# Token tiles 4 to 7 asked for one modulation product earlier, and the first norm of the last layer beside the down products before it

**Trace summary.** One profiled execution on the slowest core, in us unless ns is written; L12 is line 12 of the kernel. 1 busy time (PEld: TensorE's weight loads), 2 busy tenths in 40 slices (PEclk: granted clock), 3 DMA queues, 4 the chain that ended last, 5 costly groups with the idle time before them and its releaser, 6 DMA issues.

```text
span 2926.8 us, 48193 instructions; the slowest of 8 cores (2916.9 to 2926.8 us)
## 1 busy us (share of the span) xinstructions
PE 2661.6 (91%) x15732; PEld 1447.3 (49%) x15732; DVE 1696.1 (58%) x2827; ACT 1683.6 (58%) x2255; POOL 820.0 (28%) x768
## 2 busy tenths in 40 slices
PE   3889999999999998888889999999977999868998
PEld 2443333356666664434444666676643444443444
DVE  4464222269738935757775894687245771465751
ACT  1568999756526614679983663564255540584430
POOL 2321000015514524343330442343100442101440
PEclk6999999999999999999999999999988999989999
DMA  9300643137695682032233568678716568142565
GB/s 163 73 1 8 94 58 44 17 35 81 62 92 61 72 87 32 1 44 30 30 44 41 63 72 85 95 125 94 106 39 72 64 72 93 41 57 29 73 67 100
DMA packets 347081, 184.10 MB, mean 63 GB/s; under 512 B 144132, under 2 KB 341716, under 8 KB 346838
## 3 DMA queue, kind: packets, MB, share of 16 engines
q0 software_dynamic: 324640, 151.40, 46.1%
q1 hardware_dynamic: 22198, 29.61, 3.0%
HBM read 316.65 MB, written 15.73 MB: 114 GB/s over the span
## 4 chain that ended last, share of the span: by engine, by line
PE 70%; ACT 13%; DVE 7%; issue 6%; DMA 2%; POOL 2%; SPq 1%; ACTq 0%; DVEq 0%; POOLq 0%
PE psall L1201 42%; PE psall L1478 14%; ACT PT L1583 6%; PE psall L1298 4%; ACT PT L1590 4%; PE psall L1409 2%; PE psall L1428 2%; PE psall L1310 1%; PE psall L1371 1%; DMA ring<-w_down 1%; POOL tF L2108 1%; PE psall L1389 1%; PE psall L1446 1%; ACT tF L1540 1%; PE psall L1261 1%
## 5 line engine op out<-in xcount | busy, mean ns | idle before, releaser
L1201 PE MATMUL psall<-h,ring 128*128 128x343 bf16 (+2 forms) x5632 | 929.3, 327 | 12.1 <-ACT h L1626 12.1
L1201 PEld LDWEIGHTS psall<-h,ring 128*128 128x128 bf16 x5632 | 548.6, 97 | 387.4 <-issue 18.6
L1634 ACT ACTIVATE zt<-psall,cwT 128x341 f32<-128x341 f32 (+2 forms) x616 | 441.1, 716 | 414.1 <-PE psall L1201 287.1
L2131 POOL TENSOR_TENSOR actT<-zt,zt 128x341 bf16<-128x341 f32 (+2 forms) x308 | 344.8, 1119 | 575.3 <-ACT zt L1641 476.3
L1478 PE MATMUL psall<-actT,ring 128*128 128x341 bf16 (+2 forms) x2816 | 467.7, 327 | 3.6 <-DMA ring<-w_down 3.6
L2002 DVE SCALAR_TENSOR_TENSOR zt<-psall,cwT,zt 128x341 f32<-128x341 f32 (+2 forms) x616 | 411.7, 668 | 84.4 <-ACT zt L1634 82.7
L2004 DVE SCALAR_TENSOR_TENSOR zt<-psall,cwT,zt 128x341 f32<-128x341 f32 (+2 forms) x616 | 415.8, 675 | 66.8 <-DVE zt L2002 3.7
L1583 ACT ACTIVATE PT<-psall,negB 128x1536 bf16<-128x1536 f32 (+1 forms) x272 | 362.0, 1423 | 29.8 <-PE psall L1409 27.6
L1478 PEld LDWEIGHTS psall<-actT,ring 128*128 128x128 bf16 x2816 | 274.9, 98 | 192.8 <-issue 7.0
L2008 DVE SCALAR_TENSOR_TENSOR xT<-psall,modT,xT 128x342 f32<-128x342 f32 (+1 forms) x128 | 78.8, 617 | 342.4 <-PE psall L1478 342.2
L1590 ACT ACTIVATE PT<-psall,negB 128x1024 bf16<-128x1024 f32 (+1 forms) x183 | 229.0, 1302 | 25.9 <-PE psall L1371 19.5
(11 more groups left out here) (218 smaller groups left out, 2900.8 us busy)
## 6 DMA issues: line engine op xcount, KB each, us to landing
ring<-w_up POOLq DMA_DIRECT2D x132, 512.0 KB, 9.7
ring<-w_down POOLq DMA_DIRECT2D x48, 704.0 KB, 10.9
ring<-w_mod POOLq DMA_DIRECT2D x24, 1024.0 KB, 10.9
ys<-xst SPq DMA_DIRECT2D x16, 512.0 KB, 2.8
ring<-w_in_even POOLq DMA_DIRECT2D x6, 1024.0 KB, 13.2
ring<-w_in_odd POOLq DMA_DIRECT2D x6, 1024.0 KB, 10.3
xst<-xs SPq DMA_DIRECT2D x8, 512.0 KB, 10.2
QA<-xs SPq DMA_DIRECT2D x8, 512.0 KB, 5.5
```

The source lines that it names most:

```text
L1201: last = mm(out, lhsT=l, rhs=r, start=(i == 0), stop=(i == len(pairs) - 1))
L1634: ac(out=zt(st, s["x"])[:, 0:ln], in_=bank5(s["m"])[:, 1:1 + ln] if st.S else pair(s["m"]), func=AF.Identity, bias=cwT[:, st.L, 3, jc:jc + ...
L2131: g.tensor_tensor(out=b["actT"][:, s["j"], s["at"]:s["at"] + ln], in0=zt(s["st"], s["xa"])[:, 0:ln], in1=zt(s["st"], s["x"])[:, 0:ln], op= ...
```

**Starting point.**

- time, median of 3 runs: 2932.58 us (lowest 2931.83)
- the profiled execution's own time: 2928.28 us
- its span on the slowest core: 2926.8 us (cores 2916.9 to 2926.8)
- TensorE matmul busy: 2661.6 us, 91%
- VectorE / ScalarE / GpSimd busy: 1696.1 / 1683.6 / 820.0 us
- chain that ended last: TensorE 70%, ScalarE 13%, VectorE 7%, issue 6%, DMA 2%
- down products of P layer 0 on that chain: 51.38 us for 238 matmuls

**Task.**

```python
for layer in range(2):
    mod = split(silu(cond) @ w_mod[layer] + b_mod[layer], 6)
    h = rms_norm(x) * (1 + mod[1]) + mod[0]
    # layer 0: q, k, v and a spatial gate; layer 1: q, k, v with sinks
    x = x + mod[2] * mixer(h, w_in, w_out)
    h = rms_norm(x) * (1 + mod[4]) + mod[3]
    z = depthwise_conv3(h @ w_up[layer])
    a, g = split(z, 2)
    x = x + mod[5] * ((a * silu(g)) @ w_down[layer])
```

**Modification.** Two edits to the planner. The requests for tiles 4 to 7 wait for the third modulation product, no longer for the fourth. In P layer 0's FFN, psq of a chunk follows the residual add of that chunk's first half (tokens 0 to 511), on ScalarE for all eight chunks; pmm of a chunk follows the next chunk's down products; the last two pmm and prs follow the last down product, ahead of the barrier. Only the eight ph stay behind the barrier. The step head (VectorE copies of the shift vector) moves ahead of the down products.

```diff
-    tiles = [fetch("S", t, t - 4, tiles[t - 4], [("p_mod", o.count["mod"] - 1)]) for t in range(4, 8)]
+    tiles = [fetch("S", t, t - 4, tiles[t - 4], [("p_mod", o.count["mod"] - 2)]) for t in range(4, 8)]
...
             if not S and L == 1:
-                o.add("head", st=st, dep=())
-                for _ in prep(st, 0, 8):
-                    pass
+                for c in range(KC):
+                    o.add("ph", c=c, **ahead_norm)
...
+                ahead_norm = None
+                if not S and follows:
+                    n = o.num("ada")
+                    o.blocks[(follows.grp, follows.L, 0)] = n
+                    ahead_norm = dict(n=n, st=follows, t0=0, blk=0, hb=0, dep=())
+                    squares = []
+                    o.add("head", st=follows, dep=[("g_z", lastfin[0])])
                 for co in range(KC):
...
                     for dn in halves:
                         o.add("dn", **dn)
                         step_gens(active, 2)
+                    if ahead_norm:
+                        if co:
+                            o.add("pmm", c=co - 1, x=squares[-1], eng="a", **ahead_norm)
+                        x, xf = o.tile("pq", 4, ("p_ada", (ahead_norm["n"], co)))
+                        squares.append(x)
+                        o.add("psq", c=co, x=x, xf=xf, eng="a", **{**ahead_norm, "dep": [("g_z", lastfin[0]), ("d_dn", halves[0]["n"])]})
+                if ahead_norm:
+                    o.add("pmm", c=KC - 1, x=squares[-1], eng="a", **ahead_norm)
+                    o.add("prs", **ahead_norm)
```

**Predicted.** TensorE is busy for 91% of the span, but the change acts on two waits on the chain that sets the end. 8.3 + 5.1 = 13.4 us, 2932.6 - 13.4 = 2919 us, range 2912 to 2928.

**After the run.** Change in run time: -0.44%.

The kernel after took 2917.27 us in the median of five runs (2916.32 to 2920.71), the kernel before 2932.58 us in five runs beside them. The ratio is 0.9956, interval 0.9943 to 0.9968: faster by 0.44%, or 2932.58 x 0.0044 = 12.9 us. The medians differ by 15.3 us; the ratio gives less, as it compares the fast executions alone and leaves out two slow ones of the kernel before, 3093.53 and 3187.72 us.

A forecast was written before the change was run, and what follows sets the result against it.

The forecast's parts named there:

- The two places: Stretches where TensorE waits on the chain setting the end: the kernel's start (8.3 us) and the step into the last layer (5.1).
- The gain at the start: At the kernel's start, earlier requests for token tiles 4 to 7 were to save 8.3 us.
- the gain at the last layer's start: At the step into the last layer, squares and sums beside the down products were to save 5.1 us net.
- The requests move up by 8.6 us: At the start, requests for tiles 4 to 7 go out behind the third modulation product, 8.6 us earlier.
- The tiles take about as long as before, so 8.3 us are kept: At the start, tiles beside weights move at 272 GB/s, so 8.3 of the 8.6 us are kept.
- The weights still arrive in time: At the start, key and query weights slow down but land by about 61, before the barrier's new place at 65.
- The opposite case, weights starved past 74 us: Start gains nothing as weights land after 74; sums wait for ScalarE about 1 us at each of eight chunks: 2936 us.
- 6.6 us go between the last residual add and the first normalized chunk: Step into the last layer: 10.1 us falls to 3.5 (two sums, table load, Ln, Exp, barrier), so 6.6 go.
- The sums cost 1.5 us among the down products; net 5.1: Before the last layer: seven sums at 0.22 us between down products cost 1.5 us, leaving 5.1 us net.
- The sum, 13.4 us: Whole kernel: 8.3 us at the start plus 5.1 us at the step into the last layer.
- the first term: At the kernel's start: the 8.3 us counted as kept from the earlier requests for tiles 4 to 7.

**Why the prediction was right, and where it was not.**

The forecast was 2919 us in a range of 2912 to 2928, and 2917.27 was measured. The two places and their mechanisms were right. The gain at the start was sized too large, and the gain at the last layer's start reached the stage's attention by another way than forecast.

The main cause: two waits on the path were shortened, and by the traces the larger gain is at the start, 6.7 us against a net 5.1. With tiles 4 to 7 asked for behind the third modulation product, the first bias product came 22.3 us after that product in place of 29.0, 6.7 us sooner (means of the eight cores). With the first norm's squares, sums, Ln and Exp put ahead of the barrier, the first query of the last layer was stored 23.96 us after the last residual add in place of 29.55, 5.6 us sooner, and its attention began 6.4 us sooner (77.20 in place of 83.61), for 1.3 us more among the down products. With the requests alone changed, the first interval was 22.2 and 21.5 us in two runs and the second stayed at 29.8 and 29.6. With the norm alone changed, the second was 23.6 and 23.5 and the first stayed at 28.9 and 28.5. The parts do not touch each other. The ratios of the parts are too wide to place their shares: the requests alone gave 0.9956 (0.9913 to 0.9999) and 0.9991 (0.9973 to 1.001), the norm alone 1.0001 (0.996 to 1.0042). The spans of the cores on dies where all four had a mean granted clock of at least 0.966 do place them: 5.8 and 6.3 us less with the requests alone, 5.5 and 6.7 less with the norm alone, each good to about 1 us. So both parts count for about 6 us.

1. *The requests move up by 8.6 us.* Right: from 9.70 to 1.16 us after the start of the third product, 8.5 us.

2. *The tiles take about as long as before, so 8.3 us are kept.* This is the step that failed, a term sized too large by 1.6 us: 6.7 were kept. From the first request to the last tile's transposes it took 17.7 us in place of 16.3, and from there to the bias 3.41 in place of 3.06. The forecast carried the old flight and a rate of 272 GB/s over to a new place, where the same tiles and weights moved more slowly: from 4 to 12 us after the first request 230 GB/s in place of 269, means of the eight cores (in the first 4 us both kernels ran at about 145). That the weights stretch the flight was shown by holding them back until the fourth product: the longest flight of a tile was then 7.5 us in place of 15.7, at 299 to 328 GB/s. This agrees with the Trainium skill, DMA: Bandwidth & Descriptors, section "Issuing engines are not separate DMA queues": transfers started by different engines run on the same DMA engines and interleave. Why the mix is slower in the new place is not shown.

3. *The weights still arrive in time.* Right: in the kernel after, the idle time ahead of the bias products was 1.62 us and ended with the copy of the last tile, not with a load of weights. The opposite case, weights starved past 74 us, did not come. (3.5 MB at 272 GB/s from 46.4 us on end near 59.4 us and not at 61; nothing hangs on it.)

4. *6.6 us go between the last residual add and the first normalized chunk.* Right: 10.04 to 3.53 us, 6.5. The Ln and Exp, the table load ahead of them and the barrier cost the 3.5 us reckoned.

5. *The sums cost 1.5 us among the down products; net 5.1.* The cost was a little less, 1.3 us, as six sums and not seven stand between the first down product and the last add. The 6.5 us did not pass whole to what follows: the first query was stored 5.6 us sooner. TensorE now idles for 3.4 us right before its bias products, and its granted clock was 0.50, the 1.2 GHz level, until about 2500. The 24 projection products up to the first query took 7.29 us on the slowest core. The kernel before was at 0.50 at this step too, to about 2504 on its slowest core, but mostly before its first normalized chunk. With twelve unused sums in the idle stretch the clock held at 1.00 on two cores, and there the query was stored 22.75 us after the add. The Trainium skill, TensorE: Matmul & The Clock Gate, section "What's actually happening", says that the throttled state is the default and activity releases it; the trace agrees, 1.00 up to the wait and 0.50 after it. By the start of attention the gain was 6.4 us, and the net 6.4 - 1.3 = 5.1, the number forecast. That is luck in part: from 12 to 75 us after the add the mean granted clock was 0.95 in the kernel before and 0.98 in the kernel after, which the forecast did not have. The norm alone repeats it (0.99 twice; attention 76.5 and 76.3 us after the add), and so do the requests alone on the side of the kernel before (0.94 and 0.95; 83.9 and 83.6).

6. *The sum, 13.4 us.* The traces place 6.7 + 5.1 = 11.8, the timing gave 12.9 with an interval of 9.4 to 16.7 (0.32% to 0.57%). That the total came so near the forecast is partly the timing's own spread, as the first term was high by 1.6 us.

What stays open: the difference of 1.1 us between the 11.8 placed and the 12.9 timed. It lies inside the timing's interval, and the spans of cores in one execution differ by more. Open is also why the granted clock is lower in the kernel before from 12 us after the add on; no run changed that alone.

**What to carry to other kernels.**

When a transfer is on the path and its request waits for something it does not need, move the request up, but do not carry its flight over from the old place: here the same mix moved 230 GB/s in place of 269 from the fourth microsecond on. When work is moved ahead of a barrier, look at what TensorE does while the rest is awaited: if an idle stretch remains just ahead of its next products, price those products at the half clock, and ask how much of the half clock was hidden behind other work before. Read the gain where the engines meet again, at the start of attention here, and not at the first result alone. Read gains of a quarter of a per cent from intervals in the traces of all cores, and from the spans of cores that had the usual granted clock; the ratio of one part alone may not resolve them.

**What the runs showed of the hardware.**

- Token tiles and weights together moved 82 GB/s at 48 to 50 us and 254 at 60 to 62, with the DMA share at 0.93 and 1.08, on one core; the tiles alone moved 299 GB/s at a share of 0.92. A share near 1 says little of the rate.
- TensorE idle for 3.41 us was followed by a granted clock of 0.50, from about 2494 to 2500 on the slowest core, before it was back at 1.00. In the kernel before, idle pieces of 1.78 and 1.98 us with one product between them were followed by 0.50 to about 2504. With the idle cut to 1.36 us the clock held on two cores of eight and fell on six, with the same program.
- Two cores of one execution took 1063 and 1064 us for the first stage, where the other six took 1036 to 1039, with the same program.
